# Hybrid decoder step: the linear attention's recurrence starts four half steps later and is cleared on GpSimd, the log-sum rows are loaded during the softmax attention

**Trace summary.** The page is one execution under the profiler, slowest core; times in us unless marked ns, Lnnn a source line. Parts: engine busy times, 40 slices in busy tenths (PEclk is TensorE's granted clock), DMA queues, the critical chain, the costliest instruction groups (busy, mean ns, idle before and its releaser), DMA issues. The chain is left out here.

```text
span 2380.1 us, 36205 instructions
## 1 busy us (share of the span) xinstructions
PE 2281.7 (96%) x12996; PEld 1840.0 (77%) x12996; DVE 1699.8 (71%) x3313; ACT 805.8 (34%) x1705; POOL 299.4 (13%) x487
## 2 busy tenths in 40 slices
PE   7999999979999999999999999889999899999998
PEld 5788878767788888888878887668778636888887
DVE  6756668757685688888868887788888758556663
ACT  5332222112224422121122233776777524122121
POOL 1000012212210012222221210111111000000000
PEclk9999999999999999999999999999999999999999
DMA  8999999999996667878787888766555397434431
GB/s 263 254 278 333 280 276 271 258 248 272 289 276 211 205 190 225 276 253 276 240 264 226 264 293 300 226 228 204 166 192 177 127 319 297 186 117 162 165 146 65
DMA packets 271184, 553.40 MB, mean 233 GB/s; under 512 B 33392, under 2 KB 60480, under 8 KB 268896
## 3 DMA queue, kind: packets, MB, share of 16 engines
q1 hardware_dynamic: 200688, 358.77, 44.2%
q0 software_dynamic: 58000, 166.36, 26.9%
q10 hardware_dynamic: 12320, 25.96, 3.0%
HBM read 442.60 MB, written 191.50 MB: 266 GB/s over the span
## 5 line engine op out<-in xcount | busy, mean ns | idle before, releaser
L1663 PE MATMUL b_acc<-b_whi,a_hi 128*128 128x512 f32 x1792 | 707.0, 395 | 14.9 <-DVE b_wlo L1319 7.3
L1664 PE MATMUL b_acc<-b_wlo,a_hi 128*128 128x512 f32 x1792 | 701.4, 391 | 0.0
L1665 PE MATMUL b_acc<-b_whi,a_lo 128*128 128x512 f32 x1792 | 701.3, 391 | 0.0
L1069 ACT CAST b_whi<-b_w 128x2048 fp32r<-128x2048 f32 (+1 forms) x127 | 228.8, 1802 | 528.3 <-PE b_acc L1665 369.2
L1663 PEld LDWEIGHTS b_acc<-b_whi,a_hi 128*128 128x128 f32 x1792 | 338.9, 189 | 88.8 <-issue 9.4
L1665 PEld LDWEIGHTS b_acc<-b_whi,a_lo 128*128 128x128 f32 x1792 | 338.6, 189 | 71.2
L1664 PEld LDWEIGHTS b_acc<-b_wlo,a_hi 128*128 128x128 f32 x1792 | 339.0, 189 | 69.2
L1319 DVE TENSOR_TENSOR b_wlo<-b_w,b_whi 128x2048 fp32r<-128x2048 f32 (+1 forms) x127 | 273.1, 2151 | 92.2 <-ACT b_whi L1069 92.1
L1113 ACT ACTIVATE c_sm<-c_sm,c_ends 128x256 f32<-128x256 f32 (+1 forms) x384 | 172.5, 454 | 16.6 <-DVE c_ends L1467 16.1
L1467 DVE CUSTOM_DVE_ANT_0 c_sm<-c_p_s,c_mask 128x256 f32<-128x256 f32 (+1 forms) x384 | 120.4, 361 | 36.6 <-PE c_p_s L1752 35.3
L981 POOL DMA_DIRECT2D a_x<-tm x188 | 108.1, 586 | 259.0 <-DVE sT L1433 182.0
(11 more groups left out here) (374 smaller groups left out, 3491.3 us busy)
## 6 DMA issues: line engine op xcount, KB each, us to landing
b_w<-t SPq DMA_DIRECT2D x64, 1024.0 KB, 8.0
t<-in_w_in POOLq DMA_DIRECT2D x48, 1024.0 KB, 11.2
b_w<-in_w_in SPq DMA_DIRECT2D x47, 1024.0 KB, 7.8
a_x<-tm POOLq DMA_DIRECT2D x167, 256.0 KB, 7.1
tm<-b_st SPq DMA_DIRECT2D x128, 256.0 KB, 7.3
b_ck<-in_cache_kv_w POOLq DMA_DIRECT2D x96, 256.0 KB, 4.8
c_qk<-tm SPq DMA_DIRECT2D x96, 256.0 KB, 3.3
t<-t POOLq DMA_DIRECT2D x16, 1024.0 KB, 12.7
```

The costliest lines, as they stand in the source:

```text
L1069: nc.scalar.copy(whi[:, b % HI_RING, part, 0:w], w_raw[:, k, part, 0:w]).then_inc(w_hi, 1)
L1663: nc.tensor.matmul(out, stat_hi, mov_hi, start=first, stop=False)
L1664: nc.tensor.matmul(out, stat_hi, mov_lo, start=False, stop=False)
L1665: return nc.tensor.matmul(out, stat_lo, mov_hi, start=False, stop=last)
```

**Old kernel.**

| what | value |
|---|---|
| timed runs | 2392.01 us, median of 3 |
| profiled execution | 2381.88 us, span 2380.1 us |
| mean granted TensorE clock | 0.983 |
| TensorE matmul busy | 2281.7 us, 96% |
| DVE busy | 1699.8 us, 71% |
| ScalarE busy | 805.8 us, 34% |
| GpSimd busy | 299.4 us, 13% |

**Reference program.**

```python
h = rms_norm(x, ln_w);  proj = einsum('bsd,de->bse', h, w_in)      # 9232 columns
# branch A: softmax attention in three groups (window, dilation) = (128,1), (512,4), (2048,16), 8 heads of 64 each
o_g, lse_g = dilated_window_attn(q_g, k_g, v_g)                     # lse = max + log(sum)
w = softmax(stack(lse_g), axis=0);  o_attn = sum_g w_g * o_g        # combine the groups
# branch B: gated linear attention, 4 heads, chunks of 64 tokens
b = cumsum(log_a in the chunk);  att = where(causal, (q*exp(b)) (k*exp(-b))^T, 0)
o = att v + (q*exp(b)) state;    state = exp(b_last)*state + (k*exp(b_last-b))^T v
# merge
y = x + (sigmoid(mg_a)*((o_attn*silu(az)) W_a) + sigmoid(mg_b)*((rms_norm(o)*silu(gz)) W_b)) W_out
```

**Change tried.** The recurrence's plan starts at `FIRST_Q + 13`, so that all gates, tiles and the late tail move by four half steps (last tile F+180, LATE F+189; LAST_Q stays F+202). The memsets go to GpSimd, behind a `project_over(pool)`; DVE keeps the wait alone. Eleven of the 12 log-sum loads are issued in SP's loop, each behind a wait for the stores of the tasks that it reads; the twelfth (group 0, last four tiles) stays behind `attention_over`.

```diff
-    g_at, t_at = plan_recurrence(FIRST_Q + 9)
+    g_at, t_at = plan_recurrence(FIRST_Q + 13)
...
+                lse_at = {}
+                for g in range(3):
+                    of = [i for i, x in enumerate(tasks) if x.g == g]
+                    for n in range(3 if g == 0 else 4):
+                        last = of[4 * n + 3] if g == 0 else of[-1]
+                        lse_at.setdefault(last_unit(last).q // 2 + 7 + (2 * n if g else 0), []).append((g, 4 * n, last))
...
+                    for g, t, last in lse_at.get(s, ()):
+                        for k in range(2):
+                            sp.wait_ge(og_out[k], 16 * ((last - k) // 2 + 1))
+                        late_lse(g, t)
                     if s >= LATE // 2:
                         late_tail(s - LATE // 2 - 1)
...
+                def clear():
+                    project_over(pool)
+                    nc.gpsimd.memset(keep[:, :], 1.0).then_inc(g_cleared, 1)
+                    pool.wait_ge(g_cleared, 1)
+                    nc.gpsimd.memset(keep[:, :].rearrange("p (c t) -> p c t", t=CHUNK)[:, :, 0:1], 0.0).then_inc(g_cleared, 1)
+                    nc.gpsimd.memset(att[:, :, :, :], 0.0).then_inc(g_cleared, 1)
+                    nc.gpsimd.memset(state[:, :, :, :], 0.0).then_inc(g_cleared, 1)
...
+                clear()
                 scale_keys(0)
...
-                def clear():
-                    project_over(dve)
-                    V.memset(keep[:, :], 1.0).then_inc(g_cleared, 1)
-                    V.memset(att[:, :, :, :], 0.0).then_inc(g_cleared, 1)
-                    V.memset(state[:, :, :, :], 0.0).then_inc(g_cleared, 1)
-                    dve.wait_ge(g_cleared, 1)
-                    V.memset(keep[:, :].rearrange("p (c t) -> p c t", t=CHUNK)[:, :, 0:1], 0.0).then_inc(g_cleared, 1)
...
                         if gates_of[q] == 0:
-                            clear()
+                            project_over(dve)
                         gate_signs(gates_of[q])
...
-        def load_lse():
-            for t in range(0, NT, 4):
-                for g in range(3):
-                    sp.dma_start(lse[:, t:t + 4, g, :], OG[:, g, CH:].rearrange("(t p) c -> p t c", p=P)[:, t:t + 4, :]
-                                 ).then_inc(lse_in, 16)
+        def load_lse(g, t):
+            sp.dma_start(lse[:, t:t + 4, g, :], OG[:, g, CH:].rearrange("(t p) c -> p t c", p=P)[:, t:t + 4, :]
+                         ).then_inc(lse_in, 16)
...
-            load_lse()
+            load_lse(0, NT - 4)
```

More of the change, by code:

```diff
@@ L853, in _ @@
                     block_load_at.setdefault(form_over[n % NFORM], []).append(k)
-                SP_END = max(LATE // 2 + 6, *qk_load_at, *v_load_at) + 1
-                late_tail, late_tile, late_main = ending.sync(sp)
+                lse_at = {}
[4 more added lines that the diff above has]
+                        lse_at.setdefault(last_unit(last).q // 2 + 7 + (2 * n if g else 0), []).append((g, 4 * n, last))
+                SP_END = max(LATE // 2 + 6, *qk_load_at, *v_load_at, *lse_at) + 1
+                late_tail, late_tile, late_main, late_lse = ending.sync(sp)
                 sp.dma_start(lnw[:, :], A["ln_w"]).then_inc(const_in, 16)
@@ L2292, in main @@
                 sp.wait_ge(stored[k], 16 * (len(range(k, TILES, 2)) + (k == LAST % 2)))
-        return tail, tile, main
+        return tail, tile, main, load_lse
     def gpsimd(pool):
```

**After the run.** New time over old: 0.9939, so faster.

The kernel after took 2376.56 us (median of 4, 2375.18 to 2378.83), the kernel before, on the same chip, 2391.09 us (4 runs, 2389.68 to 2393.48). The ratio is 0.9939, 95% interval 0.9922 to 0.9956. The forecast was 2378.0 us. The profiled execution took 2376.85 us (span 2375.1).

What follows compares the result with a forecast made beforehand. Two places bound it: TensorE waiting behind DVE at 1490 to 1500 us, and bytes at 1925 to 1973 us. 5.5 + 0.5 - 0.5 + 2 + 6 + 0.5 = 14.0 us off 2392.0 gives 2378.0 us, range 2370 to 2389.

Steps and rivals of the forecast that it cites:

- 2.4 of order: At F+184: reached about 2.4 us of TensorE work earlier, because the last tile's recurrence output then comes behind it.
- Start: At F+9: DVE's 3.78 us idle and 1.77 us memsets go, 5.5 us saved; clock adds 0.5, key loads cost 0.5.
- The clock: Behind TensorE's long idle at the start: half-clock groups return to full clock, 0 to 1.5 us, value 0.5.
- the key loads: Start, task 7's keys: a loss of 0 to 2 us possible as the same bytes travel in less time; value 0.5.
- Tail: Late tail behind F+184, recurrence four half steps later: late stage starts earlier, 2 us taken, bounds -3 and 4.
- Rival D: Late tail: its serial chain decides, so tail -2 and not +2; gain 10, 2382 us; chance 0.09.
- Late stage: Moved log-sum loads let value loads go sooner; bytes decide, 6 us, plus 0.5 for products back at full clock.
- A: Late stage: its gain isn't there, since value loads wait for their buffers; gain 7.5, 2384.5 us; chance 0.17.
- B: Start: the stall moves to F+13's stores or task 7's keys; gain 10, 2382 us; chance 0.08.
- C: Shared port: GpSimd's memsets hold DVE's gate signs or copies for 1.8 us; gain 12.2, 2379.8 us; chance 0.08.
- E: Attention phase: eleven log-sum loads ahead of the tiles hold TensorE, 24 us; slower, 2402 us; chance 0.07.
- F: Start and late stage: no clock-lowering idle, late gain up to TensorE's readiness (9 us); gain 20, 2372 us; chance 0.11.

Runs made afterwards that it cites:

- e7: Kernel before with only the recurrence moved four half steps later, clearing left on DVE and log-sum loads at the end: 2374.37 us, ratio to before 0.9958.
- e8: Kernel after with GpSimd's last clearing done twelve times instead of once, ending 8.7 us later: 2367.72 us, ratio to before 0.9923.
- e10: Kernel after with the recurrence another four half steps later, at F+17: 2382.87 us, ratio to before 0.9957.
- e9: Kernel before with the late tail's three clearing instructions given to GpSimd: 2387.95 us, ratio to before 0.9983.
- e6: Kernel after with three of the late tail's four clearing instructions moved from DVE to GpSimd: 2364.60 us, ratio to before 0.9910.
- e3: Kernel after with all 12 log-sum loads put back behind the attention, keeping shift and GpSimd clearing: 2375.21 us, ratio to before 0.9941.
- e2: Kernel before with only the eleven log-sum loads moved into the attention phase: 2380.39 us, ratio to before 0.9960.
- e11: Kernel after with each in-phase log-sum load issued three times, each behind the landing of the one ahead: 2377.46 us, ratio to before 0.9937.

**Why the prediction was right.**

The total came within the range and 1.4 us from the timed value. That it came so near is partly luck. Behind the phase's start the change is worth 11.5 us where 14.0 was summed. The other 3.0 of the 14.5 between the medians stand in no mark; the projection's spread is large enough for them, but no run ties them to it, and no term foresaw them.

Which term fell short can't be read off F+24 or F+184 alone. The prediction itself had the work of the shifted recurrence pass F+184 at that mark: 5.5 from the start and 2.4 of order, 7.9 us in all, and 7.5 at the late stage's start. Measured are 6.3 at F+184 and 5.6 at `g_raw`. So 1.6 us were missing at F+184, 0.3 more in the tail, 1.0 in the late stage, and 0.4 came back behind the merge.

- *Start: 5.5 + 0.5 - 0.5 = 5.5 summed, 3.9 measured* (6.3 less the 2.4 of order). The long wait went as forecast: idle and memsets gone from DVE, the memsets hidden (e7, e8), TensorE's 6.61 us wait shorter by 5.03. But the 5.55 us that go from DVE were taken whole as TensorE's gain. From F+8 to F+32 its idle time fell by only 4.0 us (11.2 and 11.0 in before, 7.2 and 6.9 in after): behind the long wait stand shorter ones, 1.33 and 1.78 us in before, 0.99, 1.53 and 1.27 in after. From F+24 to F+184 the idle time even grew, from 16.3 us in both profiles of before to 19.4 and 19.9, where the prediction had a tile's steps meet the same steps of the attention at no cost. Part of it stands where the gate blocks fall (F+48 to F+72: 6.3 and 7.1 us), part in F+24 to F+32 (0.4 and 1.9). Which step of the gates meets which of the attention there, I tested in no run.
- *The clock.* From F+8 to F+16 TensorE was busy 1.7 us less. Up to F+32, with the missing matmuls taken off, 1.3 us of that are left in the first pair and 0.2 in the second, where the clock is granted at 0.79 from F+16 to F+24. The 0.5 out of 0 to 1.5 was a fair value. The 0.5 for the key loads no row shows: up to F+32 TensorE's waits are for DVE and ScalarE.
- *Tail: +2 summed, +1.7 measured* (5.6 less 3.9). From F+184 to `g_raw` the prediction implies 0.4 us more than before; it took 41.2 and 42.5 us in before, 42.6 and 42.5 in after. The longer wait for pair 1's `e_pn` (3.92 us) is there, and 40 more matmuls. But the idle time of the whole tail hardly changed (8.3 and 8.0 us, then 9.2 and 8.2), and less ran at the lower clock: sixteen `c_p_o` products took about 2 us twice in each profile of before (1.09 at full clock) and once at most in those of after. Rival D had -2, which would be 4.4 us more on this stretch; at F+13 that is refuted. Its mechanism comes with the next four half steps, which lengthen the stretch by 8 us (50.5 us, e10). The clearing among the links was a cost before and after (e9, e6), and the prediction left it there.
- *Late stage: 6 + 0.5 summed, 5.5 measured.* The mechanism is as forecast: bytes decide, and the merge follows the last block of `w_attn_out` at a constant distance. TensorE's own last products aren't far off: in before they wait for a value block and end only 0.6 us ahead of `f_bT_hi`. Two sizes were off. Over the first 19 us the transfers got 1.8 MB ahead (5.0 less 3.2) where 2.2 were reckoned. And the 0.5 for the clock couldn't be added: the sixteen products did come back to 3.65 us, but TensorE isn't last there, so what it gained went into a longer wait for `f_bT_lo`, 4.00 for 3.16 us. In e3, whose products don't wait for blocks either but whose weights land 59.9 us behind `g_raw`, that wait is 5.78.
- *No sum of parts.* By the end mark, the loads alone won 7.2 us (e2 against the mean of before, 905.0), the shift alone 7.9 (e7), together with the clearing 11.5. Already the shift moves the transfers forward (e3), so moving the loads away is worth only about 2 us on top of it (late 63.4 to 61.3).
- *Rivals.* A (no late gain) is refuted by the late column and B (the stall moves) by the 0.50 us at F+13, as far as the stores go; some of the idle time did move, as said. C is refuted at the start by e8, E by e2 and e11. F was not borne out: the clock is down at 0.89 and 0.79 from F+16 to F+24, and the late stage stays with the bytes.

**What to carry to other kernels.**

TensorE's long wait cost here its idle time (6.61 us) and then a slow clock (0.84 over that stretch). Move what follows the wait, not only the work behind it, and stop where the far end of the moved chain runs out of other work to hide in (here between F+13 and F+17). Compare at marks where the same work is done: F+24 came 7.0 us earlier, but with less of the recurrence behind it. And read a wait to its root: the wait for `f_bT_lo` was put down to DVE, but DVE waited for ScalarE, and ScalarE for a load, which the traces show by one constant distance. Last, look for clearing that stands in a serial chain while another engine is idle: it gave about 4 us here in either kernel.

**What I had not expected of the hardware.**

The same projection code ended at 1473.8 to 1493.3 us in fourteen executions, while F+24 and F+184, the latter 388 us behind it, repeated within 0.2 us in before (within 1.4 in after, where the clock at the phase's start differed); the median of before alone moved between 2384.7 and 2391.4 us from one chip to another. The clearing of 768 elements a partition took 0.74 us on GpSimd and 0.70 on DVE, 2304 elements 2.02 and 1.98: for this work GpSimd is as fast as DVE. Twelve loads of 32 KB in 64-byte pieces took SyncE 13.20 us where four loads of GpSimd's queue had just been issued, and 7.85 where those were 5 us ahead; the cause is argued, not tested.
